# Down weights of the experts moved from the shared load queue to ScalarE's queue

## What was changed

The sync engine asks for gate and up of experts 0 and 1, then for down of experts 0 and 1, and from there on for gate and up alone. ScalarE asks for the down weights of expert e+2 on its own queue, right after it has raised `dn_used` for expert e and before it copies out the first half of e's down products. The branch for crowded experts (`dense`, over 128 tokens in one expert) is changed in the same manner.

```diff
                     sp.dma_start(wu[b], wu_d[e]).then_inc(gu_ld[b], 16)
 
-                def down(i, b):
-                    e = i * 2 + (NE * l + b)
-                    sp.wait_ge(dn_used[b], i + (NBODY * l + 1))
-                    sp.dma_start(wd[b], wd_d[e]).then_inc(dn_ld[b], 16)
-
                 gate_up(0, 0)
-                with sp.Fori(0, NBODY - 1) as i:
-                    gate_up(i, 1)
-                    down(i, 0)
-                    gate_up(i + 1, 0)
-                    down(i, 1)
-                gate_up(NBODY - 1, 1)
-                down(NBODY - 1, 0)
-                down(NBODY - 1, 1)
+                gate_up(0, 1)
+                for b in range(2):
+                    sp.dma_start(wd[b], wd_d[NE * l + b]).then_inc(dn_ld[b], 16)
+                with sp.Fori(1, NBODY) as i:
+                    for b in range(2):
+                        gate_up(i, b)
...
-                    def y_out(i, b, first):
+                    def y_out(i, b, first, more):
                         e = i * 2 + b
                         n = count(e)
                         act.wait_ge(q["dn_mm"], e + 3)
...
                         with act.If(n > CAP):
                             ready()
                             A(y_h[b][:, 1, :], ps[:, B_DN[1], :], ACT.Copy)
+                        if more:
+                            act.wait_ge(dn_used[b], i + (NBODY * l + 2))
+                            act.dma_start(wd[b], wd_d[i * 2 + (NE * l + b + 2)]).then_inc(dn_ld[b], 16)
                         ready()
                         A(y_h[b][:, 0, :], ps[:, B_DN[0], :], ACT.Copy).then_inc(q["y_ev"], 1)
...
-                            y_out(i, b, first)
+                            y_out(i, b, first, not last)
```

More of the change, by code:

```diff
@@ L1154, in moe, with dense @@
                 with act.If(act.value_load(counts[0:1, 2 * NE:2 * NE + 1]) > 2 * CAP):
-                    with act.Fori(0, NBODY) as i:
+                    def dense(i, more):
                         base = i * BT
@@ L1171, in moe @@
                                 down(t - 1)
+                            if more and t == TC:
+                                act.wait_ge(q["dn_mm"], base + (TC + 2))
+                                act.wait_ge(dn_used[0], i + (NBODY * l + 2))
+                                act.dma_start(wd[0], wd_d[i * 2 + (NE * l + 2)]).then_inc(dn_ld[0], 16)
                         down(BT - 1)
+                        if more:
+                            act.wait_ge(dn_used[1], i + (NBODY * l + 2))
+                            act.dma_start(wd[1], wd_d[i * 2 + (NE * l + 3)]).then_inc(dn_ld[1], 16)
+                    with act.Fori(0, NBODY - 1) as i:
+                        dense(i, True)
+                    dense(NBODY - 1, False)
                 with act.Else():
```

## The program it belongs to

```python
def moe(h, router_w, router_b, w_gate, w_up, w_down):
    ...                                   # gates: top 2 of 16 experts per token
    hid = jnp.einsum('bld,edf->blef', h, w_gate)
    up = jnp.einsum('bld,edf->blef', h, w_up)
    act = jax.nn.silu(hid) * up * gates[..., None].astype(h.dtype)
    return jnp.einsum('blef,efd->bld', act, w_down)

for l in range(DEPTH):                    # DEPTH = 2, for the prompt and for the sample tokens
    h = rmsnorm(x, norm_g[l, 0]) * (1 + sc1) + sh1
    out = ...                             # even layer: attention and Hyena; odd layer: RG-LRU
    x = x + g1 * out
    h = rmsnorm(x, norm_g[l, 1]) * (1 + sc2) + sh2
    x = x + g2 * moe(h, router_w, router_b, moe_w_gate[l], moe_w_up[l], moe_w_down[l])
```

## The kernel as it stood

| | before |
|---|---|
| median of 3 runs | 1154.86 us |
| profiled execution, its time and its span | 1153.16 us, 1151.5 us |
| TensorE matmul busy | 992.7 us (86%) |
| VectorE, ScalarE, GpSimd busy | 395.0, 239.4, 118.2 us |
| main load queue | 286.32 MB, 64.6% of the engines' span |
| rate in slices 15 to 21 (432 to 633 us) | 410 to 414 GB/s |
| rate in slices 31 to 38 (892 to 1123 us) | 393 to 413 GB/s |
| share of the chain that ended last | PE 62%, DMA 15%, DVE 8%, ACT 5%, SPq 4% |

### Profiler output for the unedited kernel

One profiled execution on the slowest core, in us unless ns is written; L12 is line 12 of the kernel. 1 busy time (PEld: TensorE's weight loads), 2 busy tenths in 40 slices (PEclk: granted clock), 3 DMA queues, 4 the chain that ended last, 5 costly groups with the idle time before them and its releaser, 6 DMA issues.

```text
span 1151.5 us, 15091 instructions
## 1 busy us (share of the span) xinstructions
PE 992.7 (86%) x5288; PEld 529.8 (46%) x5289; DVE 395.0 (34%) x842; ACT 239.4 (21%) x462; POOL 118.2 (10%) x185
## 2 busy tenths in 40 slices
PE   5998999888998699997789879996968987999782
PEld 1343555435455454544344445553445544654440
DVE  4623300545746341111101564477261211101108
ACT  1320110100514301010001141892142100011102
POOL 5040600020000011000001230000000000000120
PEclk9999999998998889998999889998979989999997
DMA  9989680447664579999999672121083999999993
GB/s 328 408 249 336 209 252 2 164 148 293 223 216 161 207 268 410 410 413 414 414 414 412 251 255 77 69 74 73 1 336 111 411 412 413 412 393 406 412 410 127
DMA packets 118744, 316.48 MB, mean 275 GB/s; under 512 B 8649, under 2 KB 9834, under 8 KB 112476
## 3 DMA queue, kind: packets, MB, share of 16 engines
q1 hardware_dynamic: 105584, 286.32, 64.6%
q0 software_dynamic: 10336, 27.44, 7.4%
q10 hardware_dynamic: 2764, 1.92, 0.6%
HBM read 300.35 MB, written 15.31 MB: 274 GB/s over the span
## 4 chain that ended last, share of the span: by engine, by line
PE 62%; DMA 15%; DVE 8%; ACT 5%; SPq 4%; issue 3%; DVEq 2%; POOL 0%; ACTq 0%; POOLq 0%
PE ps L524 22%; PE ps L775 18%; DMA W<-in_moe_w_up 9%; PE ps L683 8%; PE ps L807 6%; DMA W<-in_ada_w 2%; PE ps L707 2%; SPq L333 2%; PE ps L554 2%; PE ps L541 2%; SPq L338 1%; DMA mods<-in_ada_w 1%; DMA W<-y_rows,row_i 1%; DMA y_rows<-h 1%; ACT hT L1134 1%
## 5 line engine op out<-in xcount | busy, mean ns | idle before, releaser
L524 PE MATMUL ps<-hT,W 128*128 128x384 f32 (+1 forms) x596 | 197.8, 491 | 3.0 <-ACT hT L1134 3.0
L775 PE MATMUL ps<-W,h 128*64 128x256 f32 x1280 | 152.2, 400 | 20.8 <-DMA W<-in_moe_w_up 19.7
L775 PE MATMUL ps<-W,hT 128*64 128x256 f32 x1152 | 139.7, 404 | 32.1 <-DMA W<-in_moe_w_up 23.8
L524 PEld LDWEIGHTS ps<-hT,W 128*128 128x128 f32 x596 | 112.4, 190 | 87.5 <-issue 9.6
L807 PE MATMUL ps<-W,mods 128*64 128x512 f32 x608 | 136.0, 592 | 0.0
L775 PEld LDWEIGHTS ps<-W,h 128*64 128x64 f32 x1280 | 95.5, 144 | 73.7 <-issue 33.3
L775 PEld LDWEIGHTS ps<-W,hT 128*64 128x64 f32 x1152 | 86.6, 146 | 81.5 <-issue 45.8
L1643 DVE TENSOR_TENSOR mods<-mods,ps 128x256 f32<-128x256 f32 x38 | 15.5, 420 | 270.9 <-ACT mods L1189 270.2
L683 PE MATMUL ps<-W,hT 128*128 128x512 f32 x192 | 87.4, 613 | 10.3 <-DVE hT L1883 9.2
L807 PEld LDWEIGHTS ps<-W,mods 128*64 128x64 f32 x608 | 43.4, 137 | 74.4 <-issue 70.1
L683 PEld LDWEIGHTS ps<-W,hT 128*128 128x128 f32 x192 | 36.9, 196 | 58.3 <-issue 56.7
(11 more groups left out here) (297 smaller groups left out, 964.6 us busy)
## 6 DMA issues: line engine op xcount, KB each, us to landing
W<-in_moe_w_gate SPq DMA_DIRECT2D x32, 2048.0 KB, 17.0
W<-in_moe_w_up SPq DMA_DIRECT2D x32, 2048.0 KB, 18.5
W<-in_moe_w_down SPq DMA_DIRECT2D x32, 2048.0 KB, 18.7
mods<-in_ada_w SPq DMA_DIRECT2D x30, 1024.0 KB, 5.1
W<-in_ada_w SPq DMA_DIRECT2D x18, 1024.0 KB, 9.5
W<-in_a_in_w SPq DMA_DIRECT2D x6, 2048.0 KB, 12.7
W<-in_c_in_w SPq DMA_DIRECT2D x4, 2048.0 KB, 8.3
mods<-mod_rows POOLq DMA_DIRECT2D x4, 1024.0 KB, 9.1
```

Source lines behind the costliest of these rows:

```text
L524: last = nc.tensor.matmul(out, a, b, start=(i == 0), stop=(i == len(pairs) - 1))
L775: last = nc.tensor.matmul(ps[64 * fh:64 * fh + 64, B_GU[r], col:col + 256], tok[:, k, :], w[:, k, 256 * fh:256 * fh + 256], start=(k == 0) ...
```

## Measured

Run time went up by 0.81%.

The change makes the kernel slower: 1165.6 us median of four runs (1160.09 to 1167.75) against 1155.07 us before; the ratio is 1.0081, 95% interval 1.0048 to 1.0114. The same kernel timed again beside other experiments took 1163.1 us against 1154.12 us, ratio 1.0092 (1.0060 to 1.0124). The prediction was 1160 us with a range of 1151 to 1167. The profiled execution took 1160.09 us with a span of 1158.5 us, the fastest of the first four.

A forecast was written before the change was run, and what follows sets the result against it. Weight loads at about 413 GB/s, with TensorE waiting for gate and up weights, were taken as the limit. +5 us in layer 0, -5 and +5 to +6 in layer 1 gave about +5 us: 1160 us, range 1151 to 1167.

The forecast's parts named there:

- bringing them sooner feeds nothing: Down products, both expert stages: TensorE waits 0.0 us for down weights, so earlier down loads gain nothing directly.
- the place of the loads, not the issue by ScalarE: ScalarE's 0.4 us per issue hides except before the last stored row block; passing down loads delay up loads about 5 us.
- in layer 0 the early load frees nothing: Layer 0: expert 1's down load, issued at 409.6 us, blocked nothing; the next load was issued only at 426.1 us.
- in layer 1 it takes one load out of the way: Layer 1: the up load asked for at 897.0 us, taking 18.2 us, lands some 5 us sooner.
- in layer 1 a passing load eats the early gain: Layer 1: a down load passing an up load costs about 5 us, cancelling the -5 us of the early load.
- a small share for the second queue: If the second queue gets little of the engines, up loads keep their place: 1150 us; chance of faster 0.22.
- one load, about 5 us, once per saturated stretch: Later down loads pass an up load, a single shift per stretch: +5 us in layer 0, +5 to +6 later in layer 1.

The follow-up runs named there:

- the early load alone: Kernel before, all loads on the sync engine's queue, only expert 1's down load moved ahead of expert 2's gate and up: 1150.3 us against 1154.12 us, ratio 0.9969.

## Afterwards

### Why the prediction was right or wrong

**The main cause, shown.** The down loads on their own queue pass the up loads that TensorE waits for. With that queue alone (the loads of experts 0 and 1 left in the old order) the kernel took 1171.39 us against 1154.12 us, 1.4% slower; there one up load of layer 1 took 28.7 us instead of 18.2 us while two down loads, asked for 3.6 and 14.5 us after it, landed within 14 us of their own issue. The transfers ran at 413 GB/s meanwhile, against 412 GB/s before, so the 10.5 us are two loads put in front and not a lower rate. With the early load alone it took 1150.3 us. The change is both, and took 1165.6 and 1163.1 us. On the same chip the parts give -3.8 us (1150.3 - 1154.12) and +17.3 us (1171.39 - 1154.12), together +13.5 us, and the change itself +9.0 us. The 95% intervals of the queue alone and of the change reach 5.5 and 3.7 us to either side, so the parts may simply add; that the early load is worth more inside the change is not shown.

**Right: down weights were never late, so bringing them sooner feeds nothing.** TensorE waited 0.0 us before the down products before and after, while these loads went from 18.7 to 12.5 us.

**Right: the place of the loads, not the issue by ScalarE, carries the loss.** A 32-byte load issued by ScalarE at the same place, with all weights where they were, left the time at 1153.2 us against 1154.71 us. And with everything on one queue, but each down load ahead of the up load, the kernel took 1174.34 us. A loss of this kind needs no second queue; what the order alone costs is not priced by that run, as its up loads were also asked for later.

**Right: in layer 0 the early load frees nothing, in layer 1 it takes one load out of the way.** With it alone the last gate products of layer 0 began at 634.5 us, before at 634.2 us; in layer 1 an up load fell from 18.2 to 13.2 us. Only part of the 5 us reached the end, about 3.8 us. A likely reason, not tested: from 1010 to 1040 us TensorE is busy throughout, before and with the early load, and the loads, now ahead of it, ran at 368 GB/s where they had run at 391, so the transfer engines gave back some of their lead.

**Right as far as it goes: in layer 1 a passing load eats the early gain.** The up load that fell to 13.2 us with the early load alone took 18.1 us in the change: the down load asked for 3.6 us after it landed just before it, one passing load of 5 us. But the passing did not end there. The prediction had layer 1 come out at 0 to +1 us in all; in the two traces of the change the last gate and up products of layer 1 began 6.2 and 6.8 us later, counted from the start of that stage.

**Not so: a small share for the second queue.** That was the condition on which the kernel would have become faster, 1150 us. The down loads landed in 12.5 us beside a full queue, and ahead of the up load.

**Wrong in size: "one load, about 5 us, once per saturated stretch", +10 to +11 us for both layers.** The queue alone cost about 17 us. In layer 0, forecast at +5 us, the last gate and up products began 5.9 and 9.0 us later in the two traces of the change and 12.4 us later with the queue alone. Two things were missed. An up load that is passed stays in the queue longer, and the next down load can pass it too: the 28.7 us are 10.5 us over 18.2, two loads of 5.1 us and not one. And a longer wait can be paid twice, because TensorE's clock falls in it: after the change the last 64 gate and up products of layer 1 followed a wait of 5.6 us and took 9.3 us, before they followed one of 3.0 us and took 7.1 us. The granted clock by stretch in the trace of the changed kernel (us, busy time and count for each engine, granted clock, share and rate of the transfers):

```profile
1104.00:1112.00 8.00, 8.00 (x66) 4.55 (x64) 0.54 (x2) 0.39 (x1) 0.22 (x1) 1.00 1.04 416
1113.00:1119.00 6.00, 0.56 (x4) 0.20 (x2) 0.00 (x0) 0.98 (x2) 1.05 (x2) 0.82 1.05 416
1119.00:1123.00 4.00, 3.84 (x18) 2.16 (x20) 0.00 (x0) 0.00 (x0) 0.86 (x1) 0.50 0.80 324
1123.00:1128.00 5.00, 5.00 (x46) 3.24 (x44) 0.00 (x0) 0.00 (x0) 3.78 (x5) 0.93 0.72 235
```

TensorE is nearly idle from 1113 to 1119 us, and the first products after it run at 0.50, the lower level (1.2 GHz). The second payment is not new at every wait: the last 64 products of layer 0 took 9.9 us before, after a wait of 3.7 us, and 9.9 us after the change, after one of 6.3 us. Over the whole kernel the gate and up products took 299.0 us instead of 291.9 (300.4 us in the second trace of the change, 291.7 us with only the 32-byte loads added), some 7 us more for the same work, beside 4.5 us of longer waits.

**Not in the prediction: part of the delay is hidden at the end of each stage.** These 7.1 and 4.5 us, together 11.6 us, grew the span by only 7.0 us. Before the change, VectorE's combination of the experts waited for rows that had been stored and gathered again, 1.6 us in layer 0 and 4.8 us in layer 1. The chain that ended last, layer 1, before:

```profile
1116.85 5.63 DMA W<-y_rows,row_i
1122.51 0.84 DVE W L1691
```

and after, where it comes from the gate and up products instead:

```profile
1119.16 9.35 PE ps L768 x64
1128.83 0.39 ACT mods L1192
1129.25 0.42 DVE mods L1649
```

VectorE's last work on the gate and up products came 11.9 us later in layer 1 (1129.25 instead of 1117.32 us), the combination behind it 7.1 us (1129.59 instead of 1122.51). In layer 0 the two are 5.9 and 4.2 us. The sum of the prediction, +5 us, thus became +9 to +10.5 us, about twice as much and still inside its range. That it was not further off is in part luck, since this hiding was not in the sum.

**The rule on queues, against the traces.** A down load on ScalarE's queue landed in 12.5 us while up loads on the other took 20.9 us, and a down load asked for later, on the emptier queue, landed first. The Trainium skill, page "DMA: Bandwidth & Descriptors", section "Queues, rings and completion order", says that each transfer engine goes round robin between the queues that have work, a packet at a time. The trace agrees with that as far as the passing goes. The prediction went by a store of 128 KB that lands in 5.1 us on another queue; a load of 2 MB took more than twice that. An issue takes ScalarE 0.4 us, and the fullest stretches run at 412 to 414 GB/s before and after, so the change had no rate to gain. The Trainium skill, on the same page, section "Issuing engines are not separate DMA queues", says that issuing from several engines saves only the time to initiate the transfer. The trace agrees on the rate. The 0.9% that the kernel lost comes from the passing.

**Still open:** why runs of the changed kernel spread over 7.7 us while the four runs before beside them spread over 2.1; later sets of runs of the kernel before spread over 8.8 us themselves. Also open is why the rate from 460 to 500 us fell from 411 GB/s to 405 and 400 in the two traces of the change; as an estimate that is 0.6 to 1.1 us of transfer time in 40 us, little beside the loss.

### What to carry to other kernels

Where transfers are the limit, as here, a second queue added no rate and decided who goes first: the load on the emptier queue overtook. Give that place to the load whose landing the busiest engine waits for, and not to one whose wait is 0.0 us in the profile. Before moving a load, read for both sides how long a load takes from issue to landing and what is waiting. Here the useful part was to put one load into an idle gap ahead of the stage, in the same queue (863 to 892 us ran at 111 GB/s before, at 176 GB/s with it), and that alone made the kernel 0.3% faster. And follow a delay to the end of its stage, where other work may have been waiting for something else.

### What was not expected of the hardware

- A load on one queue was passed by two loads on the other: 28.7 us to land where 18.2 us had been the time, with both down loads in 12.9 to 14.0 us and the rate unchanged (413 and 412 GB/s).
- A 2 MB load on its own queue beside a full one lands in 11.5 to 13.4 us (540 to 650 us of the changed kernel), where 2 MB at 413 GB/s would take 5.1 us (an estimate from the rate). Asked for too late it is missing: with the issue moved about one expert later, TensorE waited 39.5 us for down weights that it had never waited for.
